# Two gate products stacked over 128 rows in six of eight tiles, and a first transfer that carries three tensors

### What does this kernel compute?

```python
h = rms_norm(x, pre_norm_w)
z = h @ w_in + b_in        # q, k, v, f_logit, gate_a, x_r, gate_r, mg_a, mg_r
y_a = forgetting_attention(q, k, v, log_sigmoid(f_logit))      # 16 heads of 64
y_a = (y_a * silu(gate_a)) @ w_branch_a
xc = causal_depthwise_conv(x_r, conv_w, conv_b)                # 4 taps
xb = xc.reshape(bsz, seq, 16, 64)
r = sigmoid(einsum('bsgi,gij->bsgj', xb, rg_wa) + rg_ba)       # 16 blocks of 64 x 64
i = sigmoid(einsum('bsgi,gij->bsgj', xb, rg_wx) + rg_bx)
y_r = rg_lru(xc, r, i, rg_lambda)                              # a = exp(.. r), u = sqrt(1 - a*a) * i * xc
y_r = (y_r * silu(gate_r)) @ w_branch_r
m = sigmoid(mg_a) * y_a + sigmoid(mg_r) * y_r
out = x + rms_norm(m @ w_out, post_norm_w)
```

### What does the change do?

In tiles 2 to 7 a gate's product is taken for one block of 64 channels at a time. The input is stacked: 64 rows hold the high part of the block, the other 64 rows its low part. The weights of 128 rows hold the block twice, and their columns hold both gates, so two passes over 128 rows (gw_hi, then gw_lo) give r and i of the block. ScalarE takes the two sigmoids of a block from the two halves of the bank pair, and the second block follows when both are read. The conversions, sigmoids and low parts are split by block, and the order on ScalarE and VectorE is changed around them; the table of sigmoid is set ahead of them. The scaled keys of these tiles lie in probs in place of i_t. Gate weights are stored with zeros filled in on the host, in one transfer for each tile.

At the start one transfer (lead) brings the half slab, the first tile of x and the small table. VectorE makes the first half of h_hi, and the first matmul waits for the high halves only.

```diff
+STACKED = 2
-        kk = i_t
+        kk = (i_t,) * STACKED + (probs,) * (CT - STACKED)
+        z_st = (xc_hi, xc_lo)
+        def parts(i):
+            return 1 if i < STACKED else 2
+        def part_rows(i, j):
+            return slice(0, P) if i < STACKED else slice(j * HD, (j + 1) * HD)
...
-                load_half(0, 0, s_first_in[0])
-                sy.dma_start(h_lo_f[:, 0, 0:BANK], xt[0][:, 0:BANK]).then_inc(s_xt0, 16)
-                sy.dma_start(h_lo_f[:, 0, BANK:], xt[0][:, BANK:]).then_inc(s_xt[0], 16)
+                sy.dma_start(lead, lead_d).then_inc(s_prm, 16)
...
                 def conv_hi(i):
                     act.wait_ge(s_conv, 5 * i + 5)
-                    nc.scalar.activation(xc_hi[:, :], xc[:, :], ACT.Copy).then_inc(s_xchi, 1)
+                    for j in range(parts(i)):
+                        rows = part_rows(i, j)
+                        nc.scalar.activation(z_st[j][rows, :], xc[rows, :], ACT.Copy).then_inc(s_xchi, 1)
...
+                def gate_i_sigmoid(i, j=0):
+                    rows = part_rows(i, j)
+                    if i < STACKED:
+                        at = rows
+                        act.wait_ge(s_gp, 2 * i + 2)
+                        act.wait_ge(s_klo, 2 * i + 2)
+                    else:
+                        at = slice((1 - j) * HD, (2 - j) * HD)
+                        act.wait_ge(s_gp, 2 * i + j + 1)
+                        act.wait_ge(s_rg, 4 * i - 1)
+                    nc.scalar.activation(i_t[rows, :], ps_s[at, :], ACT.Sigmoid, bias=par("bx", i, at)).then_inc(s_i, 1)
...
                     conv_hi(i)
                     if first:
                         hi_until(ahead + 2)
+                        sigmoid_set(i)
...
+                        hi_until(ahead + 3)
+                        pv_half(b)
                         hi_until(ahead + 4)
+                    else:
+                        hi_until(ahead + 5)
+                        sigmoid_set(i)
+                        pv_half(b)
+                    gate_r_sigmoid(i, 0)
+                    gate_i_sigmoid(i, 0)
...
+                    for j in range(2):
+                        rows, to = part_rows(i, j), part_rows(i, 1 - j)
+                        dve.wait_ge(s_xchi, parts_until(i - 1) + j + 1)
+                        nc.vector.tensor_tensor(z_st[j][to, :], xc[rows, :], z_st[j][rows, :].bitcast(f32), ALU.subtract).then_inc(s_xclo, 1)
...
-                        pe.wait_ge(s_first_lo, n + 1)
...
+                            if i == 0 and kt_first(k0) and p < 2:
+                                pe.wait_ge(s_first_lo if p else s_first_hi, n + 1)
...
                 def gates(i, g):
...
-                        pe.wait_ge(s_r, i + 1)
+                        pe.wait_ge(s_r, parts_until(i - 1) + 1)
+                        if i >= STACKED:
+                            pe.wait_ge(s_i, parts_until(i - 1) + 1)
                     for b in range(2):
                         cols = slice(b * BANK, (b + 1) * BANK)
+                        if i >= STACKED:
+                            mm(ps_s[:, cols], gw_hi[:, g, :], z_st[g][:, cols], start=True, stop=False)
+                            last = mm(ps_s[:, cols], gw_lo[:, g, :], z_st[g][:, cols], start=False, stop=True)
+                            continue
                         for p, (w, z) in enumerate(((gw_hi, xc_hi), (gw_hi, xc_lo), (gw_lo, xc_hi))):
                             last = mm(ps_s[:, cols], w[:, g, :], z[:, cols], start=(p == 0), stop=(p == 2))
```

More of the change, by code:

```diff
@@ L49 @@
 SMALL = AT_BF + HEADS
+LEAD = BANK + SEQ
 V_FIRST = 4
@@ L116, in width, with build @@
     return D
-def build(nc, xt, x, pad_mask, small_d, b_merge, post_w, gate_w, slabs, out):
+def build(nc, lead_d, xt, x, pad_mask, b_merge, post_w, gate_w, slabs, out):
     f32, f32r, bf16 = mybir.dt.float32, mybir.dt.float32r, mybir.dt.bfloat16
@@ L157, in build @@
         gate_r, gate_r_f = both("gate_r", [P, CT, P])
-        merge = sb("merge", [P, 2, D])
+        first = sb("first", [P, 2 * D + SMALL])
         rv = sb("rv", [P, SEQ])
@@ L192, in build @@
         sq = [i_t[:, :], xc_lo_f[:, :], xc_hi_f[:, :], probs[:, :], p_flat[:, 0:SEQ], p_flat[:, SEQ:2 * SEQ], xc[:, :], xpad[:, PAD:]]
+        merge = first[:, 0:2 * D].rearrange("p (s c) -> p s c", c=D)
+        small = first[:, 2 * D:2 * D + SMALL]
+        lead = first[:, 2 * D - LEAD:2 * D + SMALL]
+        lead_w, x_0 = lead[:, 0:BANK], lead[:, BANK:LEAD]
         rstd_cols = probs[:, :].rearrange("p (t c) -> p t c", c=P)
-        kk = i_t
+        kk = (i_t,) * STACKED + (probs,) * (CT - STACKED)
         f_0, f_1, f_2 = (z[0:HEADS, :] for z in (probs, p_flat[:, 0:SEQ], p_flat[:, SEQ:2 * SEQ]))
@@ L218, in build @@
         s_const, s_zero, s_ones = sem("consts"), sem("rows_zeroed"), sem("ones_rows")
[L219 to L222, removed]
+        s_prm, s_padm, s_mb_in = sem("lead_in"), sem("pad_mask_stored"), sem("merge_bias_in")
+        s_xt = [None] + [sem(f"x_turned_in_{t}") for t in range(1, KT)]
+        s_first_in = sem("slab_in_1_first_half")
         s_first_hi, s_first_lo, s_h0 = sem("first_halves_hi"), sem("first_halves_lo"), sem("h_hi_0_first_half")
@@ L265, in first_values_full, with parts_until @@
                 finished(engine, ("v", 0))
+        def parts(i):
+            return 1 if i < STACKED else 2
+        def parts_until(i):
+            return sum(parts(n) for n in range(i + 1))
+        def part_rows(i, j):
+            return slice(0, P) if i < STACKED else slice(j * HD, (j + 1) * HD)
         def par(name, i, rows=slice(0, P)):
@@ L364, in gate_weights @@
                 def gate_weights(i):
-                    if i == 0:
-                        pool.wait_ge(s_zero, 4)
-                    else:
+                    if i:
                         pool.wait_ge(s_gwlo, i)
-                    for b in range(2):
-                        rows = slice(b * HD, (b + 1) * HD)
-                        pool.dma_start(gw_raw[rows, :, rows], gate_w[i, rows, :, :]).then_inc(s_gw, 16)
+                    pool.dma_start(gw_raw[:, :, :], gate_w[i]).then_inc(s_gw, 16)
                 tabs = [0]
@@ L435, in _ @@
                 pool.wait_ge(s_c_out, 32)
-                pool.wait_ge(s_zero, 6)
+                pool.wait_ge(s_zero, 5)
                 forget_rows(0)
@@ L504, in first_hi, with h_high_rest @@
                     cols = slice(b * BANK, (b + 1) * BANK)
-                    act.wait_ge(w_in_sem[n] if b else s_first_in[n], 16)
-                    nc.scalar.activation(w_hi[:, n, cols], w_lo_f[:, n, cols], ACT.Copy).then_inc(s_whi if b else s_first_hi, 1)
+                    act.wait_ge(w_in_sem[n] if b else (s_first_in if n else s_prm), 16)
+                    raw = w_lo_f[:, n, cols] if n or b else lead_w
+                    nc.scalar.activation(w_hi[:, n, cols], raw, ACT.Copy).then_inc(s_whi if b else s_first_hi, 1)
                     done[0] += b
                 def x_squared(kt):
-                    nc.scalar.activation(sq[kt], h_lo_f[:, kt, :], ACT.Square).then_inc(s_sq, 1)
+                    nc.scalar.activation(sq[kt], h_lo_f[:, kt, :] if kt else x_0, ACT.Square).then_inc(s_sq, 1)
                 def h_high(kt):
                     act.wait_ge(s_xt[kt], 16)
[L514 to L520, removed]
+                    nc.scalar.activation(h_hi[:, kt, :], h_lo_f[:, kt, :], ACT.Copy, scale=par("pre", kt)).then_inc(s_hhi, 1)
+                def h_high_rest():
+                    nc.scalar.activation(h_hi[:, 0, BANK:], x_0[:, BANK:], ACT.Copy, scale=par("pre", 0)).then_inc(s_hhi, 1)
                 def forget_gates():
@@ L540, in keys_hi @@
                         rows = slice(h * HD, (h + 1) * HD)
-                        nc.scalar.activation(k_hi[rows, h, :], kk[rows, :], ACT.Identity, bias=par("k", i, rows)).then_inc(s_khi, 1)
+                        nc.scalar.activation(k_hi[rows, h, :], kk[i][rows, :], ACT.Identity, bias=par("k", i, rows)).then_inc(s_khi, 1)
                 def queries_one(i):
@@ L554, in conv_first @@
                     act.wait_ge(s_xrz, i + 1)
-                    act.wait_ge(s_zero, 4)
+                    act.wait_ge(s_zero, 3)
                     act.wait_ge(s_tab, 16)
@@ L569, in gate_weights_hi, with sigmoid_set, gate_r_sigmoid @@
                     nc.scalar.activation(gw_hi[:, :, :], gw_raw[:, :, :], ACT.Copy).then_inc(s_gwhi, 1)
[L571 to L578, removed]
+                def sigmoid_set(i):
+                    nc.scalar.activation(st8[:, 1, TT:TT + 1], st8[:, 0, TT:TT + 1], ACT.Sigmoid).then_inc(s_warm, 1)
+                def gate_r_sigmoid(i, j=0):
+                    rows = part_rows(i, j)
+                    act.wait_ge(s_gp, 2 * i + j + 1)
+                    nc.scalar.activation(r_t[rows, :], ps_s[rows, :], ACT.Sigmoid, bias=par("ba", i, rows)).then_inc(s_r, 1)
+                def gate_i_sigmoid(i, j=0):
+                    rows = part_rows(i, j)
+                    if i < STACKED:
```

(118 more changed lines are left out.)

16 lines of the change are left out of this document (5 added, 11 removed).

### What does the profiler show before the change?

The page is one execution under the profiler, slowest core; times in us unless marked ns, Lnnn a source line. Parts: engine busy times, 40 slices in busy tenths (PEclk is TensorE's granted clock), DMA queues, the critical chain, the costliest instruction groups (busy, mean ns, idle before and its releaser), DMA issues. The chain is left out here.

```text
span 468.9 us, 5778 instructions; the slowest of 8 cores (457.4 to 468.9 us)
## 1 busy us (share of the span) xinstructions
PE 452.3 (96%) x2154; PEld 369.7 (79%) x2154; DVE 349.2 (74%) x408; ACT 302.1 (64%) x370; POOL 41.6 (9%) x99
## 2 busy tenths in 40 slices
PE   1999999999999999999999999999999999999995
PEld 1789988788888878888888888888888888886563
DVE  3892797878699758877679755878659665995795
ACT  4971497754967795539946693549746684569631
POOL 4313010211000010001000100001000100000000
PEclk9989999899999999999999989999899989999988
DMA  7932065436111951139301261147401451087821
GB/s 206 318 129 90 1 176 194 145 97 179 46 45 16 274 169 45 48 98 273 96 33 49 95 181 45 48 120 250 117 16 45 124 152 45 24 312 246 264 99 45
DMA packets 17611, 58.07 MB, mean 124 GB/s; under 512 B 2640, under 2 KB 2768, under 8 KB 17584
## 3 DMA queue, kind: packets, MB, share of 16 engines
q1 hardware_dynamic: 14912, 51.98, 34.7%
q0 software_dynamic: 2528, 5.64, 4.6%
q10 hardware_dynamic: 144, 0.09, 0.1%
HBM read 53.37 MB, written 0.72 MB: 115 GB/s over the span
## 5 line engine op out<-in xcount | busy, mean ns | idle before, releaser
L819 DVE TENSOR_TENSOR w_lo<-w_lo_f,w_hi 128x1024 fp32r<-128x1024 f32 (+2 forms) x68 | 80.4, 1204 | 16.0 <-ACT w_hi L462 15.9
L462 ACT ACTIVATE w_hi<-w_lo_f 128x1024 fp32r<-128x1024 f32 (+2 forms) x68 | 69.4, 1041 | 9.5 <-PE ps_b L1310 5.4
L1310 PE MATMUL ps_b<-h_hi,w_hi 128*128 128x512 f32 x224 | 72.8, 407 | 0.0
L1310 PE MATMUL ps_b<-h_hi,w_lo 128*128 128x512 f32 x224 | 71.3, 401 | 0.0
L1310 PE MATMUL ps_b<-h_lo,w_hi 128*128 128x512 f32 x224 | 71.1, 399 | 0.0
L1310 PE MATMUL ps_a<-h_hi,w_hi 128*128 128x512 f32 x128 | 42.6, 415 | 9.5 <-ACT h_hi L520 9.5
L1310 PEld LDWEIGHTS ps_b<-h_lo,w_hi 128*128 128x128 f32 x224 | 43.5, 194 | 9.4
L1310 PEld LDWEIGHTS ps_b<-h_hi,w_lo 128*128 128x128 f32 x224 | 43.6, 194 | 9.4
L1310 PEld LDWEIGHTS ps_b<-h_hi,w_hi 128*128 128x128 f32 x224 | 41.8, 194 | 7.9 <-DVE w_lo L866 0.3
L1310 PE MATMUL ps_a<-h_hi,w_lo 128*128 128x512 f32 x128 | 41.5, 407 | 0.0
L1310 PE MATMUL ps_a<-h_lo,w_hi 128*128 128x512 f32 x128 | 41.4, 406 | 0.0
(11 more groups left out here) (235 smaller groups left out, 892.9 us busy)
## 6 DMA issues: line engine op xcount, KB each, us to landing
w_lo_f<-in_slabs SPq DMA_DIRECT2D x76, 512.0 KB, 5.3
h_lo_f<-in_slabs SPq DMA_DIRECT2D x4, 1024.0 KB, 9.7
h_lo_f<-in_xt SPq DMA_DIRECT2D x7, 512.0 KB, 11.7
k_hi<-k_hi POOLq DMA_DIRECT2D x14, 256.0 KB, 7.8
w_lo_f<-in_slabs SPq DMA_DIRECT2D x4, 256.0 KB, 8.3
merge<-in_b_merge POOLq DMA_DIRECT2D x2, 512.0 KB, 6.2
w_lo_f<-in_slabs SPq DMA_DIRECT2D x2, 408.0 KB, 15.4
h_lo_f<-in_xt SPq DMA_DIRECT2D x2, 256.0 KB, 7.5
```

The lines of the kernel that those rows point to most:

```text
L462: nc.scalar.activation(w_hi[:, s % RING_HI, 0:width(m)], w_lo_f[:, m % RING_LO, 0:width(m)], ACT.Copy).then_inc(s_whi, 1)
L819: nc.vector.tensor_tensor(w_lo[:, m % RING_LO, 0:width(m)], w_lo_f[:, m % RING_LO, 0:width(m)], w_hi[:, s % RING_HI, 0:width(m)].bitcast(f ...
L1310: last = mm(dst[:, b * BANK:(b + 1) * BANK], w[:, cols], h[:, kt, b * BANK:(b + 1) * BANK], start=(kt == 0 and p == 0), stop=(kt == KT - 1 ...
```

### How long did it take before?

| | |
|---|---|
| time, median of 3 runs | 471.63 us (468.98 to 472.5) |
| the profiled execution's own time | 470.71 us |
| its span on the slowest core | 468.9 us |
| TensorE matmuls busy | 452.3 us, 2154 of them |
| VectorE busy | 349.2 us |
| ScalarE busy | 302.1 us |
| mean granted TensorE clock of the eight cores | 0.961 to 0.993 |

### Faster or slower?

Change in run time: -1.0%.

The kernel went from 471.73 us (median of 10 runs, 468.98 to 473.87) to 467.22 us (10 runs, 462.98 to 469.62): 4.5 us less, ratio 0.990 with a 95% interval of 0.9873 to 0.9926. So it is about 1% faster.

What follows compares the result with a forecast made beforehand. TensorE, busy 452.3 of 468.9 us, was taken to set the end: 471.6 - 5.5 (matmuls) - 0.4 (start) + 1.0 (new waits) = 466.7, put at 466.5 us with a little allowance unused; range 462.5 to 470.5.

Steps and rivals of the forecast that it cites:

- 24 x 0.23 = 5.5 us comes off: Gates of tiles 2 to 7: four matmuls in place of six, 24 fewer at a step of 0.23 us, 5.5 us less.
- 1.0 us of new waits: Allowance for TensorE waiting on the new order, with least room in the last tile before its scores: 1.0 us more.
- The start gives 0.4 us: Before the first matmul: one transfer brings the data at about the same time, two engines convert at once, 0.4 us less.
- The second gate's wait is hidden: Between a tile's two gates: the 2.3 us wait for two sigmoids mostly hides behind 5.6 us of other matmuls.
- the way to slower: ScalarE's weight conversions delay sigmoids; TensorE stands 1.8 us at six second gates, 10.8 us, giving 476.5; slower by over 1%: 0.07.
- ScalarE gets 21 us more, VectorE 7, both have room: Conversions and sigmoids of 64 rows in six tiles add 21 us to ScalarE, 7 to VectorE, busy 302 and 349 us.

Runs made afterwards that it cites:

- the new order: Kernel before given the stacked gates' split conversions and sigmoids and changed ScalarE and VectorE order; with all matmuls and the new start 458.08 us, ratio 0.9936.
- 24 less: 24 matmuls left out of the gates of tiles 2 to 7: in the kernel before 458.77 us; with stacked gates, changed order and old start 455.23 us.
- the first comparison: The changed kernel against the kernel before, 10 runs each: 467.22 us against 471.73 us, ratio 0.990.

### Why was the prediction right, and which of its steps were not?

The main cause of the measured gain: 24 matmuls of TensorE fewer, taken out together with a change in the order of work on ScalarE and VectorE, without which the cut pays 2.1 us of its counted 5.5. With the old start, on one chip, leaving 24 matmuls out of the kernel before gave 2.1 us; leaving them out with the new form of the gates and its order gave 5.7 us. That form and order alone, with all matmuls, gave 1.8 us on the same chip (458.08 against 459.91 us, both with the new start) and 1.1 us on the cores of a second chip whose clock had not moved. So the parts alone make 3.2 to 3.9 us, and 1.8 to 2.5 us of the 5.7 came only from having both. The new start added 1.0 us. Which piece of the new form does it (the order, the split of the sigmoids, the table set ahead, the place of the keys, the transfer of the gate weights) was not tested piece by piece.

That the forecast of 466.5 us meets the measured 467.22 us so closely is in part luck: errors of about 0.6 to 2 us each went against each other. The cut was worth less than counted, the order and the start more, and a lower clock took part of it back.

- "24 x 0.23 = 5.5 us comes off, since TensorE is idle only ahead of its first matmul": this step failed. In tiles 4 to 6 it held (2.5 us for 12 matmuls left out in the old order). But the time from the first gate of tile 2 to the second of tile 3 stayed at 62.6 us with six matmuls left out, while three waits, for ScalarE's first sigmoid, its staging of a chunk and a weight's low part from VectorE, grew from 0.5, 0.6 and 0.7 to 0.8, 1.0 and 1.0 us. In all, the cut measured 2.1 us in the old order. In the new order it is worth 3.9 to 4.6 us (the 5.7 less the 1.1 or 1.8 of the order), and 4.0 us by the stages. The sign of it stood in the trace of the kernel before. TensorE's idle time there is 9.5 us ahead of the first matmul and 1.0 us elsewhere, but a matmul counts as busy for 0.39 us where the next can follow after 0.23, so a short wait hides under it. The weight loads show it (core 2, 148 to 226 us, total, times, longest):

```profile
PEld ps_a L1333 <- ACT stage L470: 0.5, 1, 0.5
...
PEld ps_a L1324 <- DVE w_lo L819: 0.5, 1, 0.5
PEld ps_s L1427 <- ACT xpad L573: 0.5, 1, 0.5
```

- The prediction took the order for something that could only cost, and counted 1.0 us of new waits. That was missed: with all matmuls the new order took the stage of tiles 2 and 3 from 62.6 to 60.9 us, 1.7 us less, and with six fewer it was 59.9. The last stage, from the first gate of tile 7 on, got 0.7 us longer with all matmuls and 0.5 us longer with 24 less. Scores wait there for the second sigmoid of i. So the new order gained 1.1 us by these stages where 1.0 us of cost was counted.
- "The start gives 0.4 us, as one transfer brings the same data at about the same time and two engines convert side by side": mis-sized, and for the wrong reason. On the mean of the cores the data had landed 1.1 us earlier, at 6.5 us in place of 7.6, and the way from there to the first matmul was only 0.2 us shorter. The first matmul came 1.4 us earlier. The start alone took 1.0 us off the time (459.91 against 460.89 us). The transfer carries 856 KB, not 876.
- "The second gate's wait is hidden": right. The sigmoids between the gates of tile 3 ended 2.5 us before TensorE wanted the banks again. In all five traces with the new order, on every core and in every one of tiles 2 to 7, the first matmul of the second product started 0.23 to 0.26 us after the matmul before it. So the way to slower that the prediction feared, 1.8 us of waiting at the second gate of each of six tiles, did not come about.
- "ScalarE gets 21 us more, VectorE 7, both have room": right in size, 20.3 and 7.4 us, and in sum over the kernel they had room. It was the places in the queue that counted, not the sums.
- The clock was not in the sum. On the second chip, where it was granted equally (0.984 to 0.986), the changed kernel was 6.2 us faster by the cores' spans. On the die where it was granted at 0.956 against 0.970 before, 2.4 us were left. A clock lower by 0.001 goes with 0.3 us more span in the runs of every kernel here, which by estimate is 4.4 us of that. In the first comparison the slowest core of the changed kernel had 0.944 to 0.957 in nine of its ten runs, and that of the kernel before 0.964 in the one execution whose clocks are known. Read off at one clock, 0.965, from straight lines through the spans, the kernel before has 466.6 us (8 cores of one execution) and the changed kernel 460.7 us (80 spans of ten), an estimated 5.9 us less. So the change was worth about 6 us at an equal clock, and a lower clock gave back some 1 to 2 us of it in the measured 4.5 us. What lowered the clock stays open.

### What carries over to other kernels?

An engine that is busy for 96% of the span is not free of waits: a few waits of 0.5 us of its weight loads in a stage can mean that another queue sets the pace there, and that work cut from the busy engine only makes them longer. So take the work out and look at the start-to-start time of each stage, tile by tile, before the count of removed instructions is priced in full; then reorder the queue that the waits name. When such a cut and a reordering come together, run each alone as well: here 2.1 and 1.8 us alone were 5.7 us together.

### What did the runs show of the hardware?

- Two sigmoids over 64 rows and 1024 columns took 1.10 and 1.12 us, one over 128 rows and 1024 columns 1.12; a scaled copy over 128 rows took 0.71 us for 512 columns and 1.13 us for 1024. So ScalarE's time followed the columns, not the rows.
- The same program's time differed from one occasion to the next by more than the change is worth: the kernel before took 460.9, 469.5 and 471.7 us on three occasions (the first two on two different chips), with granted clocks of 0.997, 0.970 on the slower die of the second, and (in its one profiled execution of the third) 0.961 to 0.993.
- On the two occasions on which the clock varied, over 40 to 80 spans of each of three kernels, a granted clock lower by 0.001 went with a span longer by 0.30 to 0.32 us.
- With two kernels in which TensorE waits less, one die's granted clock was 0.956 in place of 0.970; the new order with all matmuls, 1.1 us shorter on one die, was 2.9 us longer on the other. That the fewer waits are the reason was not shown. The Trainium skill, page "Perfetto Trace Analysis", section "Matmul Optimizations", says: "The matmul engine dynamically scales power based on utilization, so it's important that matmuls execute back-to-back in batches." In these runs the clock of that die did differ between the kernels, but with fewer gaps it was the lower one.
- One transfer of 856 KB, the first of its queue, had landed at 6.5 us on the mean of the cores (5.5 to 7.6), where the same data in transfers of 256, 256 and 256 KB on that queue and 88 KB on another had the first half of x there at 7.6 us (6.5 to 9.0) and all of it at 8.3; the cores' mean first matmul moved from 8.6 to 7.2 us.
